# Attention with stacked fp32r logits, transposed unscaled probabilities and a value product per query tile

### What does this kernel compute?

```python
log_f = jax.nn.log_sigmoid(f_logit + b_forget)            # per head and token
c = jnp.cumsum(log_f, axis=-1)
logits = jnp.einsum('bhqd,bhkd->bhqk', qb, kf) * HEAD_DIM ** -0.5 + cb[..., :, None] - c[..., None, :]
logits = jnp.where(key_pos[None, :] <= q_pos[:, None], logits, -jnp.inf)
p = jax.nn.softmax(logits, axis=-1)
y = jnp.einsum('bhqk,bhkd->bhqd', p, v)
x = x + jnp.concatenate([y_pool, y_attn], axis=-1) @ w_out
```

### What does the change do?

The projection splits q and k into an fp32r rounded part and an fp32r rest (ScalarE rounds, VectorE subtracts, for every tile) and stores both, and -c likewise. The logits are two fp32r products in place of one f32 product: [q rounded; q rest] against [k rounded; k rounded], and [q rounded; ones; ones] against [k rest; -c rounded; -c rest]; a chunk under 256 keys is computed 256 wide. The scaling of the probabilities goes; each query tile's unscaled transposed probabilities are the stationary operand, V the moving one (64 columns), and ScalarE scales the rows as it evacuates the product. The rows y are transposed at the end of each pair and split there. The exponential runs two tiles ahead. The first two heads are loaded from the projection stage.

```diff
@@ projection
+            def qk_round(act, n):
+                act.wait_ge(s_g, n + 1)
+                act.wait_ge(s_st[n % 4], stored_before(n - 8))
+                act.activation(stage_hi[n % 4][:], psum[n % 4][:], ACT.Copy, scale=qk_scale(n)).then_inc(s_qh, 1)
+            def qk_rest(dve, n):
+                dve.wait_ge(s_qh, n - N_Q + 1)
+                dve.scalar_tensor_tensor(out=stage_lo[n % 4][:], in0=psum[n % 4][:], scalar=qk_scale(n),
+                                         in1=stage_hi[n % 4][:].bitcast(F32), op0=ALU.mult, op1=ALU.subtract).then_inc(s_ql, 1)
+        def load_head(sp, h, s):
+            q = bass.ds(h * HD, HD)
+            for part in range(2):
+                sp.dma_start(QS[s][part * HD:(part + 1) * HD].bitcast(F32), qk_d[0, part, q]).then_inc(s_ld[s], 16)
+            for part in range(2):
+                sp.dma_start(KS[s][part * HD:(part + 1) * HD].bitcast(F32), qk_d[1, 0, q]).then_inc(s_ld[s], 16)
+            sp.dma_start(QA[s][0:HD].bitcast(F32), qk_d[0, 0, q]).then_inc(s_ld[s], 16)
+            sp.dma_start(KA[s][0:HD].bitcast(F32), qk_d[1, 1, q]).then_inc(s_ld[s], 16)
+            sp.dma_start(KA[s][HD:QK_ROWS].bitcast(F32), negc_d[bass.ds(h, 1)].rearrange("h a s -> (h a) s")).then_inc(s_ld[s], 16)
+            sp.dma_start(VH[s][:], v_d[:, q].rearrange("(k p) d -> p k d", p=P)).then_inc(s_ld[s], 16)
                 for n in range(N_Q, GRP):
-                    store(sp, n, n - 8)
+                    store(sp, n)
+                    if n == N_Q + 12:
...
+                        load_head(sp, 0, 0)
+                        load_head(sp, 1, 1)
@@ attention, GpSimd
-                    for n in range(QT):
-                        w = min(tile_of(n)[1] + 1, 4) * P
-                        pool.wait_ge(s_rr, QT * j + n + 1)
-                        pool.tensor_tensor(prob(n)[:, 0:w], prob(n)[:, 0:w], rrs[:, n:n + 1].to_broadcast([P, w]),
-                                           ALU.mult).then_inc(s_Pn[0], 1)
@@ attention, ScalarE
+                def y_rows(j, n):
+                    h2, qi = tile_of(n)
+                    act.wait_ge(s_O, QT * j + n + 5)
+                    act.wait_ge(s_rr, QT * j + n + 1)
+                    act.activation(ytok[:, qi, h2 * HD:(h2 + 1) * HD], psum[7][:, 0:HD], ACT.Copy,
+                                   scale=rrs[:, n:n + 1]).then_inc(s_Oy, 1)
                 exp(0, 0)
+                exp(0, 1)
                 with act.Fori(0, NH // 2) as j:
                     for n in range(QT):
-                        if n + 1 < QT:
-                            exp(j, n + 1)
+                        if n + 2 < QT:
+                            exp(j, n + 2)
...
                         evac_pt(act, j, n, 0)
+                        if n >= 1:
+                            y_rows(j, n - 1)
+                        if n == 6:
...
+                            act.activation(yp_hi[:, bass.ds(j, 1), :], ypool[:, bass.ds(j, 1), :], ACT.Copy).then_inc(s_oh, 1)
+                        if n in (10, 13):
...
+                            act.activation(raw_r[half][:, q, :], raw[4 + half][:, q, :], ACT.Copy).then_inc(s_oh, 1)
+                    round_y(j, OUTER)
+                    y_rows(j, QT - 1)
+                    round_y(j, INNER)
@@ attention, VectorE (the reciprocal stays)
-                    if n % 2 == 0:
-                        dve.wait_ge(s_rr, QT * j + n + 1)
-                        dve.tensor_scalar(prob(n)[:, 512:w], prob(n)[:, 512:w], rrs[:, c:c + 1], None,
-                                          ALU.mult).then_inc(s_Pn[1], 1)
+                def rest_y(j, part):
+                    dve.wait_ge(s_yh, 2 * j + part + 1)
+                    dve.tensor_tensor(four_tiles(ya_lo, j, part), psum[5 + part][:].rearrange("p (a b t) -> p a b t", a=2, b=2),
+                                      four_tiles(ya_hi, j, part).bitcast(F32), ALU.subtract).then_inc(s_yl, 1)
@@ attention, TensorE
                     for c0 in range(0, w, 512):
                         c1 = min(c0 + 512, w)
-                        pe.matmul(o[:, c0:c1], QC[h2][:, qi * P:(qi + 1) * P], KC[h2][:, c0:c1],
-                                  start=True, stop=c1 < w)
+                        keys, q = slice(c0, max(c1, c0 + 256)), slice(qi * P, (qi + 1) * P)
+                        pe.matmul(o[:, keys], QS[h2][:, q], KS[h2][:, keys], start=True, stop=False)
+                        pe.matmul(o[:, keys], QA[h2][0:QK_ROWS, q], KA[h2][0:QK_ROWS, keys],
+                                  start=False, stop=c1 < w)
                 def transposes(j, n):
+                    pe.wait_ge(s_P, QT * j + n + 5)
...
-                def product(j, h2, g):
+                def product(j, n):
+                    h2, qi = tile_of(n)
...
-                    last_k = 2 * g + 1
-                    for k in range(last_k + 1):
-                        c = P if k == last_k else 0
-                        last = pe.matmul(psum[7][0:HD, c:2 * P], VH[h2][:, k, :], pt[h2][g][:, k, c:2 * P],
-                                         start=(k == 0), stop=(k == last_k))
+                    for k in range(qi + 1):
+                        last = pe.matmul(psum[7][:, 0:HD], prob_t(n)[:, k, :], VH[h2][:, k, :], start=(k == 0), stop=(k == qi))
                         transposes(j, n)
-                        for h2 in range(2):
-                            if n - NT * h2 in PRODUCT_AT:
-                                product(j, h2, PRODUCT_AT[n - NT * h2])
-                    for g in (2, 1):
-                        product(j, 1, g)
+                        if n >= 1:
+                            product(j, n - 1)
+                    y_transposes(j, OUTER)
+                    product(j, QT - 1)
+                    y_transposes(j, INNER)
@@ output projection: the splits of y_attn (round_y, rest_y) and TensorE's wait for them go
-                    if half == 0:
-                        pe.wait_ge(s_yl, i + 1)
```

More of the change, by code:

```diff
@@ L144, in build @@
         m = Map(nc, end - 4 * 4 * S - 2 * P, end)
-        QC = [m.take(f"q_rows{i}", [P, S], F32) for i in range(2)]
-        KC = [m.take(f"k_rows{i}", [P, S], F32) for i in range(2)]
+        QS = [m.take(f"q_stack{i}", [P, S], F32R) for i in range(2)]
+        KS = [m.take(f"k_stack{i}", [P, S], F32R) for i in range(2)]
         maskb = m.take("mask", [P, P], BF16)
@@ L162, in build @@
                                for i, s in enumerate(("z", "abs", "ln", "neg_c"))]
+        nch = m.take("neg_c_rounded", [NH, S], F32R, at=x_at)
+        ncl = m.take("neg_c_rest", [NH, S], F32R, at=x_at + 4 * D)
+        grow_at = m.at
         grow = m.take("g_mix_row", [P, D], F32)
+        u_at = m.at
         ubuf = [m.take(f"u{i}", [P, PAD + S], F32) for i in range(2)]
         usum = [m.take(f"u_sum{i}", [P, PAD + S], F32) for i in range(2)]
+        pout_at = m.at
         pout = [m.take(f"pool_out{i}", [P, S], F32) for i in range(2)]
+        stage_at = m.at
         stage = [m.take(f"stage{i}", [P, 512], F32) for i in range(4)]
+        stage_hi = [m.take(f"stage_rounded{i}", [P, 512], F32R, at=stage_at + 4 * 512 * i) for i in range(4)]
+        stage_lo = [m.take(f"stage_rest{i}", [P, 512], F32R, at=grow_at + 4 * 512 * i if i < 2 else None) for i in range(4)]
+        QK_ROWS = HD + 2
+        QA = [m.take(f"q_and_ones{i}", [P, S], F32R, at=u_at + 4 * S * i) for i in range(2)]
+        KA = [m.take(f"k_rest_and_neg_c{i}", [P, S], F32R, at=u_at + 4 * S * (2 + i)) for i in range(2)]
+        VH = [m.take(f"v_head{i}", [P, NT, HD], F32, at=pout_at + 4 * NT * HD * i) for i in range(2)]
         wp = m.take("w_pool_sb", [P, NG, P], F32)
@@ L203, in build @@
         s_st = [sem(f"proj_stored{i}") for i in range(4)]
+        s_qh = sem("qk_rounded")
+        s_ql = sem("qk_rest_done")
+        s_nh = sem("neg_c_rounded_done")
+        s_nl = sem("neg_c_rest_done")
+        s_ld = [sem(f"head_landed{i}") for i in range(2)]
         s_f = sem("forget_logits")
@@ L261, in h_round, with stored_before, store @@
                 act.activation(hT_r[:, :, tok], hT[:, :, tok], ACT.Copy).then_inc(s_hc, 1)
-            def store(sp, n, slot):
-                sp.wait_ge(s_ge[n % 2], n // 2 + 1)
+            def stored_before(slot):
+                k = slot // 4
+                return 16 * min(k, 2) + 32 * max(k - 2, 0)
+            def store(sp, n):
                 if n < N_U:
[L267 to L271, removed]
+                    sp.wait_ge(s_ge[n % 2], n // 2 + 1)
+                    sp.dma_start(v_d[n * P:(n + 1) * P, :], stage[n % 4][:]).then_inc(s_st[n % 4], 16)
+                    return
+                ft, half = divmod(n - N_Q, 2)
+                rows, cols = slice((ft % 4) * P, (ft % 4 + 1) * P), slice(half * 512, half * 512 + 512)
+                sp.wait_ge(s_qh, n - N_Q + 1)
+                sp.dma_start(qk_d[ft // 4, 0, rows, cols], stage_hi[n % 4][:].bitcast(F32)).then_inc(s_st[n % 4], 16)
+                sp.wait_ge(s_ql, n - N_Q + 1)
```

(140 more changed lines are left out.)

90 lines of the change are left out of this document (34 added, 56 removed).

### What does the profiler show before the change?

One profiled execution on the slowest core, in us unless ns is written; L12 is line 12 of the kernel. 1 busy time (PEld: TensorE's weight loads), 2 busy tenths in 40 slices (PEclk: granted clock), 3 DMA queues, 4 the chain that ended last, 5 costly groups with the idle time before them and its releaser, 6 DMA issues.

```text
span 2137.5 us, 38642 instructions
## 1 busy us (share of the span) xinstructions
PE 2029.7 (95%) x14666; PEld 1814.3 (85%) x14666; DVE 798.4 (37%) x1898; ACT 679.4 (32%) x1157; POOL 258.9 (12%) x272
## 2 busy tenths in 40 slices
PE   7999788879959999999999999999999999999997
PEld 4577444448758999999999999999999999999997
DVE  3342355543345544554455443222222222222214
ACT  4522244432205544554455453111111111111113
POOL 1000122220021011101110111111111111111110
PEclk9999999999969999999999999999999999999999
DMA  5221511113269989988998999777888877777775
GB/s 188 65 84 55 178 30 30 30 33 118 99 213 379 325 300 324 332 316 308 325 334 305 315 330 329 276 277 256 287 291 280 286 259 255 256 255 257 254 245 192
DMA packets 243609, 495.29 MB, mean 232 GB/s; under 512 B 20039, under 2 KB 20679, under 8 KB 243536
## 3 DMA queue, kind: packets, MB, share of 16 engines
q1 hardware_dynamic: 228144, 449.35, 59.2%
q0 software_dynamic: 15408, 45.34, 7.4%
q10 hardware_dynamic: 16, 0.03, 0.0%
HBM read 461.13 MB, written 42.11 MB: 235 GB/s over the span
## 4 chain that ended last, share of the span: by engine, by line
PE 69%; DMA 1%; issue 1%; ACT 0%; DVE 0%; SPq 0%; DVEq 0%; POOL 0%; POOLq 0%; ACTq 0%
PE ps L1713 44%; PE ps L1722 12%; PE ps L1761 3%; PE ps L1763 3%; PE ps L1762 3%; PE ps L1695 3%; PE ps L1785 1%; DMA weights<-in_w_down 1%; PE ps L1684 1%; PE ps L1767 0%; SPq L1353 0%; DMA xg_rows<-h2g_d,row_index_next 0%; ACT w_down_rest L1444 0%; DVEq L1329 0%; ACT final_dump L1527 0%
## 5 line engine op out<-in xcount | busy, mean ns | idle before, releaser
L1713 PE MATMUL ps<-xg,weights 128*128 128x128 f32 (+3 forms) x8192 | 973.8, 281 | 0.8 <-DVE xg L1430 0.8
L1713 PEld LDWEIGHTS ps<-xg,weights 128*128 128x128 f32 x8192 | 966.2, 191 | 2.8 <-issue 1.2
L1722 PE MATMUL ps<-hidden,weights 128*128 128x136 f32 (+2 forms) x2048 | 271.8, 286 | 0.0
L1722 PEld LDWEIGHTS ps<-hidden,weights 128*128 128x128 f32 x2048 | 258.7, 190 | 0.0
L1596 DVE TENSOR_SCALAR glu<-ps,b_up_t 128x128 f32<-128x128 f32 (+3 forms) x256 | 74.2, 352 | 477.1 <-PE ps L1713 477.0
L1398 POOL DMA_INDIRECT acc_d<-y_rows,row_index_now x62 | 92.6, 1493 | 921.8 <-ACT y_rows L1514 460.6
L1459 ACT ACTIVATE glu_sigmoid<-glu 128x512 f32<-128x512 f32 (+3 forms) x64 | 42.1, 658 | 490.5 <-DVE glu L1596 490.5
L1582 DVE TENSOR_TENSOR w_down_rest<-weights,w_down_rest 128x1024 fp32r<-128x1024 f32 x128 | 148.1, 1219 | 31.5 <-ACT w_down_rest L1444 31.5
L1450 ACT ACTIVATE weights_r<-weights 128x1024 fp32r<-128x1024 f32 x128 | 129.5, 1050 | 11.1 <-DVE w_down_rest L1582 7.6
L1444 ACT ACTIVATE w_down_rest<-weights 128x1024 fp32r<-128x1024 f32 x128 | 124.2, 1041 | 11.9 <-DMA weights<-in_w_down 11.9
L1385 POOL DMA_INDIRECT xg_rows<-h2g_d,row_index_next x64 | 77.2, 1206 | 376.7 <-DVE row_index_next L1568 367.0
(11 more groups left out here) (246 smaller groups left out, 2090.7 us busy)
## 6 DMA issues: line engine op xcount, KB each, us to landing
weights<-in_w_up SPq DMA_DIRECT2D x128, 2048.0 KB, 8.4
weights<-in_w_down SPq DMA_DIRECT2D x64, 2048.0 KB, 13.0
weights<-in_w_in SPq DMA_DIRECT2D x4, 2048.0 KB, 10.3
xt<-in_x SPq DMA_DIRECT2D x8, 512.0 KB, 4.5
qk_d<-stage SPq DMA_DIRECT2D x16, 256.0 KB, 2.0
weights<-in_w_out SPq DMA_DIRECT2D x2, 2048.0 KB, 19.3
x_res<-in_x SPq DMA_DIRECT2D x8, 512.0 KB, 3.9
acc_d<-x POOLq DMA_DIRECT2D x8, 512.0 KB, 5.0
```

Source lines behind the costliest of these rows:

```text
L1713: last = pe.matmul(o, raw[c][:, k, t * P:(t + 1) * P], xg[:, k, 0:w], start=(k == 0), stop=(k == KT - 1))
L1722: last = pe.matmul(o, raw[c][:, k, t * P:(t + 1) * P], hid[:, k, 0:w], start=(k == 0), stop=(k == KT - 1))
```

### What were the times without the change?

| | us |
|---|---|
| time before, median of 3 runs (2138.3 to 2139.68) | 2139.54 |
| profiled execution, its own time | 2139.2 |
| profiled execution, span | 2137.5 |
| TensorE busy, whole span | 2029.7 |
| VectorE busy | 798.4 |
| ScalarE busy | 679.4 |
| GpSimd busy | 258.9 |

### What happened to the run time?

Change in run time: -1.3%.

| | before | after |
|---|---|---|
| median, us | 2139.0 (2138.3 to 2139.7) | 2111.4 (2104.6 to 2120.1) |
| ratio to before, 95% interval | | 0.9873 (0.9834 to 0.9912) |
| profiled execution: own time / span | 2139.2 / 2137.5 | 2104.6 / 2102.6 |
| granted TensorE clock over the span | 0.983 | 0.976 (other runs 0.965 to 0.972) |
| first logits product / first product of the output projection, us | 238.4 / 470.6 | 233.5 / 434.9 |

The change is faster by 28 us in the median. The runs of the changed kernel spread over 15 us, and the slower ones are those with the lower granted clock. Behind the attention stage nothing differs: both kernels need about 1667 us from the first product of the output projection to the end.

The account below looks back on a forecast made before the run. The prediction took the attention stage's TensorE stream and the latency of the chain behind it as the bound. Savings of 31 us in the pairs plus 7 and 4 at the edges gave 42 us, hence 2097 us (2074 to 2118).

Parts of the forecast that it names:

- cheaper logits: Attention logits: two fp32r products should take half the f32 product's 15.1 us, some 8 us with padding, saving 7 us per pair.
- The row of 1.47 us: Profile reading behind the logits estimate: 896 key columns of f32 logits take 1.47 us, so a pair's 9,216 take 15.1 us.
- The product near its old cost because of its weight loads: Probabilities times V: 36 blocks per head remain; moving operand shrinks to 64 columns, but loading 128-wide weights holds cost near today's.
- The scaling of the probabilities leaves the path: Between exponential and transposes: 1.04 us on GpSimd per wide tile goes, before which TensorE idled 1.44 us; VectorE's part goes too.
- The stall behind the exponential two ahead: ScalarE evacuates a tile only after the exponential two tiles ahead; product waits about 4 us, two steps take 5.5 to 5.8.
- A pair of heads from 53 to 54 down to 46 us: Attention stage: each pair of heads falls to about 46 us, saving 4 x 7.7 = 31 us.
- The edges of the stage, 7 us at its start and 4 at its end: Attention stage's ends: early loads take most of the 7.6 us wait for v; output projection starts about 4 us earlier.

### Why was the prediction right in its total and wrong in its parts?

I forecast 2097 us (2074 to 2118); 2111.4 us was measured, a gain of 28 us where 42 us were forecast. Direction and range held, but in part by luck: the term that was to bring most of the gain, 28 us from cheaper logits, brought next to nothing, and the total is near because a part that I had counted as no gain made up for it. What carried the measured gain is that part: with the f32 logits, the scaling and the old lead of the exponential all put back, so that only the product per query tile, the splits spread over the pair and the early loads were left of the change, the kernel took 2109.1 us, 30 us less than before. The rest of the change cancels itself. Leaving out the scaling brings 30 us and the lead of two tiles takes 34 us back: the changed kernel with the exponential one tile ahead took 2077.2 us, and 2106.9 us with the scaling put back as well.

- **Cheaper logits, 7 us per pair of heads: mis-sized, for want of a term for the clock.** The stream did get shorter: from the first record of a tile's logits to its mask product, 640 keys took 1.08 us in f32 and 0.78 us as two fp32r products, padding and all. (The row of 1.47 us that I read as 896 keys is the tile of 768; its own stream takes 1.31 us, which gives 15.7 us per pair in place of my 15.1, so this slip moves nothing.) At full clock, one head's eight query tiles took 21.8 us against 24.2 us with f32 logits, 19 us over eight heads. But with the logits alone put back to f32 the kernel took 2112.5 us, no more than 1 us above the change and within its spread, with the granted clock at 0.99 in the attention stage in place of 0.89. With the old lead and the scaling put back, fp32r logits brought 2 us, and the clock went from 0.98 to 0.86. What was saved in streamed columns was given back by running part of the stage at 1.2 GHz.
- **The clock had no term in my sum at all.** In the profiled run it fell to half at about 270 us and stayed there for over 20 us, with no wait of TensorE above 0.72 us in the 20 us before the fall; two steps took 7.74 us there against 4.98 us at full clock. Streaming V twice in each product, which computes nothing new, made the kernel 14 us faster (2097.6 us), with the clock of the stage at 0.95 in place of 0.89. The page "TensorE: Matmul & The Clock Gate" of the Trainium skill, section "Why this matters for your kernels", says to avoid long idle gaps between bursts of matmuls to keep the throughput; the trace shows that short gaps alone were no safeguard here.
- **The product near its old cost because of its weight loads: right.** 12 records took 1.45 us, 0.12 us each, for 64 columns, and 1.50 us with the columns doubled, so the streamed columns do not set the pace. All products together, 320 records, were busy for 70.7 us before; the 576 records after were busy for 79.2 us, and for 74.0 us with the exponential one tile ahead, where the clock mostly held. The same page, section "LDWEIGHTS (loading the stationary operand)", puts a load at its columns divided by 1.2, which for 128 columns is 107 ns; the trace agrees within 15 ns at full clock; at half clock the 12 records took 2.66 us.
- **The scaling of the probabilities leaves the path: right only without the lead of two tiles.** In the change's own order, putting it back cost 1 us (2112.6 us). With the exponential one tile ahead it cost 30 us, with 22 us of waits for GpSimd on TensorE and the clock of the stage at 0.86 in place of 0.96; at full clock the eight tiles of a head took 21.0 against 19.1 us, 15 us over eight heads, so I estimate half for the path and half for the clock. I counted its removal as a gain without asking whether the stall already hid it.
- **The stall behind the exponential two ahead: the mechanism right, its price not.** I had the product wait about 4 us from the step's start; it waits 3.7 us. I put two steps at 5.5 to 5.8 us; at full clock they take 5.0 us. I counted the stall as something given back within a gain, but never compared it with the order left as it was. That comparison is 34 us, the largest single number in this case. Part of it is the clock: without the stall it held 1.00 from 250 to 390 us. The eight tiles of a head took 21.8 us at full clock with the lead of two and 19.1 us with the lead of one, 22 us over eight heads, and the wider product gave back 14 us with the stall in place: two ways to the same estimate, some 20 us for the stall itself and 12 to 14 for the clock.
- **A pair of heads from 53 to 54 down to 46 us: 55.7 down to 50.3 us measured.** The start was misread, as the stretches that I took for pairs are 1 to 3 us short of one, so 5.4 us were saved per pair in place of 7.7. That it is not more has the two reasons above; the same kernel without the stall takes 40.7 us.
- **The edges of the stage, 7 us at its start and 4 at its end: about right in their sum only.** The first logits start 4.9 us earlier, as a wait of 2.6 us stands in place of the 7.6 us for v, and from the last logits to the output projection it is 11.2 us in place of 19.6. Together that is 13 us.

The 30 us that the product per query tile, the spread splits and the early loads bring together divide as follows in the trace of the kernel with only these. The first logits start at 233.9 us (4.5 us earlier than before), the way from the last logits to the output projection is 12.9 us (6.7 us less), and the way between the two is 191 us in place of 212.6. Most of these last 22 us lie inside the heads and not at the ends of the pairs: the eight tiles of a head took 22.7 us in place of 24.9, about 18 us over eight heads. TensorE's waits for VectorE's evacuation of the transposed probabilities, 17.0 us in 27 waits before, are down to 3.7 us in 4 there, while those for GpSimd's scaling rose from 13.5 to 18.7 us. What stays open is whether the new form of the product or the spread splits did this, as neither was tried alone. Nor was it tried what exactly makes the clock fall.

### What carries over to other kernels?

When one change removes work from a chain and also deepens the lead on an in-order engine, price the two apart: an engine that must first do a later tile's work cannot release this tile's, and the lead can cost more than the removal brings. When a stream on TensorE gets cheaper without the wait behind it getting shorter, look at the granted clock of that stretch before booking the gain. An experiment that only adds streaming and gets faster, as here by 14 us, is a clear sign that the clock is part of the cost.

### What did the runs show of the hardware?

- The clock fell to half in a stretch in which TensorE was busy by the profile for 3.1 to 3.6 of every 4 us (256 to 272 us of the changed kernel's trace) and had no wait above 0.72 us; it then stayed at 0.50 while TensorE was busy for 19.5 of 20 us.
- Repeating a moving operand of 64 f32 columns behind a weight load of 128 cost almost nothing at full clock (1.50 us in place of 1.45 for 12 records) and raised the clock of the stage from 0.89 to 0.95.
- Within the changed kernel's four runs the time went with the clock over the span, from 2104.6 us at 0.976 to 2120.1 us at 0.965; with V streamed twice the spread was 3 us at 0.983 to 0.985. A low clock alone does not bring the spread: with only the scaling put back it was 3 us at 0.972 to 0.975.
